# The output tails of tiles 0 to 3 moved behind the front part of the last segment, in a hybrid encoder block with expert retrieval

## The chip, the cores and the metric

One core of one Trainium2 chip runs the whole program. The metric is the time on the device in microseconds, the median of several runs of the same kernel.

## What is computed

One layer over 1024 tokens of width 1024, all in float32. Its last parts are what the change is about:

```
x = x + (g_gla * y_gla + g_swa * y_swa) @ w_out[i]                      # two token mixers, "front"
x = x + peer_ffn(rmsnorm(x, norm_ffn[i]), peer_wq[i], ...)              # 8 heads x 16 experts a token
ple_gate = jax.nn.sigmoid(rmsnorm(x, norm_ple[i]) @ w_ple_gate[i])      # the "tail", per token
x = x + ple_gate * (p[i] @ w_ple_proj[i])
return rmsnorm(x, norm_final)
```

`peer_ffn` projects each token to 8 heads x 256 (`w_q`), scores 128 keys for each half of a head, takes the best 16 of the 256 sums, and adds `gate * gelu(x . u[e]) * v[e]` for the 16 experts e of each head. u and v lie side by side in one table of 16384 rows of 8 KB.

## The kernel before, in words

**Rows.** Tokens go in 8 tiles of 128. A tile has 8 heads x 16 = 128 expert rows, 1024 in all. For each, POOL gathers 128 table rows of 8 KB by an indirect DMA (L546) into one of NS = 10 slots of `uv`; VectorE makes the dot product with u (L1299); ScalarE applies gelu and the gate (`weights`, L1039 and L1044); then v times its weight is added to the tile's sum either on VectorE (`add_row`, L1327) or on PE, as a matmul with a diagonal matrix into `ysum` (L784; ScalarE makes the diagonal, L1053). Which rows PE takes is fixed by `ON_PE`: 5 of 16 in tiles 0 and 1, 8 of 16 in tiles 2 to 5, 12 of 16 in tiles 6 and 7 (save the first 6 of a tile). A slot is free for the next gather when its row has been added.

**Steps.** Everything is laid out in steps from -65 to 521. Step n has the dots of rows 2n and 2n+1, for 0 <= n < 512; 64 steps make a tile. Besides the rows each engine does, in the order of its steps, the stages that `plan()` has put there; PE does a stage at its step, ScalarE and VectorE one step later. Every engine's program is in this one fixed order.

**Stages.** The front part of the layer goes by segments of 1, 1, 2, 2 and 2 tiles (`SEGS`); segment 3 is tiles 4 and 5, segment 4 tiles 6 and 7. A front begins with the 14 stages of `OPENING` (norm, transposes, and the first projections gk, gq, gr, sk, sv), goes on with `front_names`, and ends with its queries, wq0 to wq8: each projects one head (a weight piece of 1 MB, a `slab`, in a ring of three that SP fills: `next_weights`, L464), scores the keys of the head before, and lets VectorE find the 16 best (`largest`, L1149 to L1155). A front must be ready 12 steps ahead of its first tile's rows (`DUE`). For two tiles a piece is 16 matmuls of 128x256, which the trace shows as x32; a row of ysum is two of 128x512, shown as x4.

**Tails.** Five groups (`GROUPS`): tiles 0-1, 2-3, 4-5, 6 and 7, each with T0 (square sums), gn, T1 (normalize, transpose), pg0 to pg3 (four pieces, sigmoid), pp (projection of p, one piece), mx (combine, on VectorE) and T2 (last norm). x after the experts was stored to DRAM (`x2_d`), and the tail reads it back into bufA (L499), where fronts have their hT and x1. Before the change `HOST = {0: 3, 1: 4}` puts tail 0 among the queries of segment 3 and tail 1 among those of segment 4, by `closing(s)`: queries and tail stages in turn, two steps apart. For that, the input of segment 4 goes into bufC and is loaded after wq8 (the buffer `xs`), and ScalarE waits ahead of segment 4's `nx` for tail 0's T2 and ahead of its hT for tail 0's store. Where a segment hosts nothing, `closing` puts the opening of the next segment among the queries. Tails that no segment hosts follow in order, each stage two steps after the one before, and begin not before the fourth step after their last tile:

```python
            begin = max(found[-1][0] + 3, PER_TILE * (tiles[-1] + 1) + 4)
            for i, n in enumerate(TAIL):
                stand(q, n, begin + 2 * i)
```

On SP, `after_stage` at T0 waits for the output store of the tail before (`tail_out`), then loads x2, p (L502) and the gain (L503); at T2 it waits for VectorE and stores the output (L507). SP's program is in order, too.

Of the kernel before, what the change touches and what calls it, by code (L numbers as in the profile page):

```python
# [34 lines left out]
NSEG = len(SEGS)  # L35
# [39 lines left out]


GROUPS = ((0, 1), (2, 3), (4, 5), (6,), (7,))
HOST = {0: 3, 1: 4}
GUEST = {h: q for q, h in HOST.items()}
TAIL = ["T0", "gn", "T1", "pg0", "pg1", "pg2", "pg3", "pp", "mx", "T2"]  # L80
LAST_GROUP = len(GROUPS) - 1
# [27 lines left out]
def closing(s):  # L109

    wq = [(s, f"wq{j}") for j in range(2, NH + 1)]
    if s in GUEST:
        t = [(GUEST[s], n) for n in TAIL]
        return [t[0], wq[0], t[1], t[2], wq[1], t[3], wq[2], t[4], wq[3], t[5], wq[4], t[6], wq[5], t[7], wq[6], t[8],
                t[9]]
    if s + 1 == NSEG:
        return wq
    o = [(s + 1, n) for n in OPENING]
    return [wq[0], o[0], wq[1], o[1], wq[2], *o[2:4], wq[3], *o[4:6], wq[4], *o[6:8], wq[5], *o[8:10], wq[6], *o[10:]]
# [22 lines left out]
def plan():  # L142

    found = []

    def stand(of, n, step):
        at = {name: at for at, o, name in found if o == of}
        step = max(step, found[-1][0] if found else step, at.get(BEHIND.get(n), step - 1) + 1)
        found.append((step, of, n))

    for s in range(NSEG):
        names = front_names(s)
        if not s or s - 1 in GUEST:
            names = OPENING + names
        due = DUE[s]
        last = len(names) - 1
        begin = found[-1][0] + 1 if found else due - last
        for i, n in enumerate(names):
            stand(s, n, begin + i * (due - begin) // last)
        pace = 2 if s in GUEST else 1 if s else 0.5  # L160
        for i, (of, n) in enumerate(closing(s)):
            stand(of, n, due + math.ceil(pace * (i + 1)))
    for q, tiles in enumerate(GROUPS):
        if q == LAST_GROUP:

            stand(q, "pp", PER_TILE * NTILE - 16)
            stand(q, "gn", PER_TILE * NTILE - 14)
            for i, n in enumerate(n for n in TAIL if n not in ("pp", "gn")):
                stand(q, n, END + 2 + i)
        elif q not in HOST:  # L170
# [3 lines that stand above are left out]
    return found  # L174


PLAN = plan()
FIRST, LAST = PLAN[0][0], PLAN[-1][0] + 1
STEP_OF = {(s, n): at for at, s, n in PLAN}
# [37 lines left out]
USES_END, _n = {}, 0  # L217
# [12 lines left out]
VEC_ORDER, _n = {}, 0  # L230
# [13 lines left out]
def seg_of(i):  # L244
    return max(s for s in range(NSEG) if AT[s] <= i)
# [11 lines left out]
def build(nc, a, out):  # L257
    with ExitStack() as ctx:
# [6 lines left out]
        def sem(name):  # L265
            return ctx.enter_context(nc.semaphore(name))
# [116 lines left out]
        bank_full = sem("bank_full")  # L383
        emptied = sem("emptied")
        vec_step = sem("vec_step")
        vec_done = sem("vec_done")
# [9 lines left out]
        x1_out = sem("x1_out")  # L396
        gffn_in = sem("gffn_in")
        tile_set = sem("tile_set")
# [36 lines left out]
        WRITES = [sum(t > 1 for t in SEGS[:s]) for s in range(NSEG + 1)]  # L435

        SETS = [AT[s] + s for s in range(NSEG)] + [NTILE + NSEG]
# [6 lines left out]
        def last_batch(s):  # L444
            return 2 * SEGS[s] - 1
# [3 lines left out]
        @block.sync  # L449
        def _(sp):  # L450
            def later(t, s):
                return t[AT[s] + 1:AT[s] + SEGS[s]].rearrange("t p d -> p t d")

            def x_rows(s):
                return x_t[:, AT[s]:AT[s] + SEGS[s], :]

            loaded = Count()

            def next_weights():
                m = loaded.next() - 1  # L460
                _, name, _ = LOADS[m]
                if m >= RS:
                    sp.wait_ge(bank_full, LOADS[m - RS][2])
                sp.dma_start(slab[:, m % RS, :], a["slabs"][PIECES.index(name)]).then_inc(slab_in[m % RS], 16)  # L464

            def weights_for(n):

                while loaded.n < len(LOADS) and STEP_OF[LOADS[loaded.n][0]] <= n:
                    next_weights()

            def after_stage(at, s, n):

                if at == 1 and n == "bgs3":

                    sp.wait_ge(bank_full, USES_END[s, "bgs3"])
                    sp.dma_start(x1[:, 0:SEGS[s], :], x_rows(s)).then_inc(xres_in, 16)
                if at == 2 and n == "swo3":
                    sp.wait_ge(vec_done, VEC_ORDER[s, "swo3"])

                    sp.dma_start(g_ffn[0:1, :], a["g_ffn"].unsqueeze(0)).then_inc(gffn_in, 16)  # L480
                if at == 2 and n == "wo3" and SEGS[s] > 1:
                    sp.wait_ge(vec_done, VEC_ORDER[s, "wo3"])
                    sp.dma_start(later(x1_d, s), x1[:, 1:SEGS[s], :]).then_inc(x1_out, 16)
                if s + 1 < NSEG and at == 1 and n == (f"wq{NH}" if s in GUEST else "swo3"):
                    sp.wait_ge(bank_full, USES_END[s, n])
                    sp.dma_start(xs[s + 1][:, 0:SEGS[s + 1], :], x_rows(s + 1)).then_inc(x_in, 16)
                if at == 0 and n == ("pp" if s == LAST_GROUP else "T0"):
                    tiles_of = GROUPS[s]
                    t0, tt = tiles_of[0], len(tiles_of)
                    if s in HOST:  # L490
                        sp.wait_ge(x1_out, 16 * WRITES[HOST[s] + 1])
                        sp.wait_ge(tile_set, SETS[HOST[s] + 1])
                        sp.wait_ge(vec_done, VEC_ORDER[HOST[s], "rt"])
                    else:
                        sp.wait_ge(tail_out, 16 * s)
                    if s != LAST_GROUP:
                        for t in tiles_of:
                            sp.wait_ge(x2_out[t % 2], 16 * (t // 2 + 1))
                        sp.dma_start(x2[s][:, 0:tt, :], x2_d[t0:t0 + tt].rearrange("t p d -> p t d")).then_inc(x2_in, 16)  # L499
                    if s in HOST:  # L500
                        sp.wait_ge(bank_full, USES_END[HOST[s], f"va{last_batch(HOST[s])}"])
                    sp.dma_start(tpT[:, :, 0:tt * P], a["pT"][:, :, t0 * P:(t0 + tt) * P]).then_inc(tp_in, 16)  # L502
                    sp.dma_start(g_fin[0:1, :], a["g_fin"].unsqueeze(0)).then_inc(gfin_in, 16)  # L503
                if at == 2 and n == "T2":
                    sp.wait_ge(vec_done, VEC_ORDER[s, "T2"])
                    t0, tt = GROUPS[s][0], len(GROUPS[s])
                    sp.dma_start(out_t[:, t0:t0 + tt, :], x2[s][:, 0:tt, :]).then_inc(tail_out, 16)  # L507

            sp.dma_start(xs[0][:, 0:SEGS[0], :], x_rows(0)).then_inc(x_in, 16)
            for dst, src in firsts:  # L510
                sp.dma_start(dst, src).then_inc(first_in, 16)
            while loaded.n < RS:
                next_weights()
            for dst, src in consts:
                sp.dma_start(dst, src).then_inc(const_in, 16)
            for n in range(FIRST, LAST + 3):
                i, at = divmod(n + 5, PER_TILE)
                if at == 0 and i in MOVED:

                    sp.wait_ge(x1_out, 16 * WRITES[seg_of(i) + 1])  # L520
                    if i >= 2:
                        sp.wait_ge(x2_out[i % 2], 16 * (i // 2))
                    sp.dma_start(acc[:, i % 2, :], x1_d[i]).then_inc(acc_in[i % 2], 16)
                i, at = divmod(n - 3, PER_TILE)
                if at == 0 and 1 <= i < NTILE:
                    sp.wait_ge(x2_done, i)
                    sp.dma_start(x2_d[i - 1], acc[:, (i - 1) % 2, :]).then_inc(x2_out[(i - 1) % 2], 16)
                for at in range(3):
                    for s, name in AT_STEP.get(n - at, []):
                        after_stage(at, s, name)  # L530
                weights_for(n + 2)
            assert loaded.n == len(LOADS)
            sp.wait_ge(tail_out, 16 * len(GROUPS))
# [907 lines left out]
```

## Time and profile before

| | |
|---|---|
| median of 3 runs | 3489.82 us (3489.47 to 3491.05) |
| the profiled execution | 3499.62 us, span 3497.7 us |
| PE busy | 2812.3 us (80%) |
| VectorE (DVE) busy | 2545.7 us (73%) |
| ScalarE (ACT) busy | 1408.8 us (40%) |
| GpSimd (POOL) busy | 1295.0 us (37%) |
| DMA | 1368.16 MB, mean 391 GB/s |
| mean granted TensorE clock | 0.896 of 2.4 GHz |

Busy shares are averages over all steps. PE is the busiest engine, and the DMA queues move 391 GB/s over the whole span; the rate of a stretch, beside its busy engines, tells what bounds it there.

### The profile page before, as it was taken

How to read it: one execution, taken by the hardware profiler on the slowest of the kernel's cores; microseconds unless marked ns; L12 is line 12 of the kernel's file. 1: busy time of each engine (PE TensorE's matmuls, PEld its weight loads, DVE VectorE, ACT ScalarE, POOL GpSimd, SP SyncE). 2: the span in 40 equal slices, each digit the busy share in tenths (PEclk: the TensorE clock that was granted, in tenths of full speed). 3: DMA queues.
4: the chain of work that ended last, by engine and by line, in shares of the span. 5: the costliest groups of instructions: out<-in, count | busy, mean ns of one | idle time of the engine just before them, and what ended most of it. 6: DMA issues, size and time to landing. Idle time of an engine off the chain costs nothing.

```text
span 3497.7 us, 35411 instructions
## 1 busy us (share of the span) xinstructions
PE 2812.3 (80%) x11212; PEld 1908.0 (55%) x11212; DVE 2545.7 (73%) x5362; ACT 1408.8 (40%) x3573; POOL 1295.0 (37%) x1028
## 2 busy tenths in 40 slices
PE   8879878987887997776876969988796887758675
PEld 7867666755565864443543637655474644224223
DVE  0147658797878878888777896788778885776664
ACT  2325433535424343444333443444434434434332
POOL 0012223343433334544444343344344443554441
PEclk9999889988898999987987989999898998978787
DMA  6579989999999999999999999999999999999995
GB/s 241 199 292 419 397 353 421 421 415 394 374 388 421 356 399 421 421 419 411 421 421 396 407 403 421 421 421 421 391 413 420 415 388 413 408 421 422 421 421 217
DMA packets 193631, 1368.16 MB, mean 391 GB/s; under 512 B 22155, under 2 KB 24075, under 8 KB 29734
## 3 DMA queue, kind: packets, MB, share of 16 engines
q0 software_dynamic: 147456, 1073.81, 74.5%
q1 hardware_dynamic: 45990, 292.09, 21.0%
q8 instruction: 91, 1.49, 0.2%
q14 instruction: 94, 0.77, 0.1%
HBM read 1356.38 MB, written 9.44 MB: 390 GB/s over the span
## 4 chain that ended last, share of the span: by engine, by line
PE 40%; DMA 31%; DVE 13%; issue 7%; ACT 6%; POOL 2%; DVEq 0%; POOLq 0%; SPq 0%; ACTq 0%
DMA uv<-in_uv,idx 26%; PE bank L589 14%; PE bank L599 11%; PE ysum L784 9%; DVE acc L1327 4%; DMA slab<-in_slabs 3%; DVE uv L1299 3%; POOL uv L546 2%; PE bank L656 1%; DVE lidx L1155 1%; ACT bufX L860 1%; DVE vals L1152 1%; DVE bufE L1149 1%; PE bank L578 1%; ACT dots L1044 1%
## 5 line engine op out<-in xcount | busy, mean ns | idle before, releaser
L546 POOL DMA_INDIRECT uv<-in_uv,idx x1024 | 1294.8, 1264 | 2146.1 <-PE ysum L784 966.7
L1299 DVE SCALAR_TENSOR_TENSOR uv<-uv,hbuf 128x1024 f32<-128x1024 f32 x1024 | 1246.3, 1222 | 448.0 <-DMA uv<-in_uv,idx 423.2
L784 PE MATMUL ysum<-uv,diag 128*128 128x512 f32 x2004 | 1065.1, 673 | 425.3 <-ACT diag L1053 418.4
L784 PEld LDWEIGHTS ysum<-uv,diag 128*128 128x128 f32 x2004 | 405.7, 212 | 939.6 <-ACT diag L1053 515.3
L1327 DVE SCALAR_TENSOR_TENSOR acc<-uv,dots,acc 128x1024 f32<-128x1024 f32 x523 | 669.1, 1279 | 87.7 <-ACT dots L1044 78.6
L1039 ACT ACTIVATE dots<-dots 128x2 f32<-128x2 f32 x512 | 103.0, 201 | 1028.2 <-DVE uv L1299 1025.8
L589 PE MATMUL bank<-bufA,slab 128*128 128x256 f32 (+1 forms) x2400 | 448.0, 347 | 13.8 <-DMA slab<-in_slabs 13.7
L589 PEld LDWEIGHTS bank<-bufA,slab 128*128 128x128 f32 x2400 | 399.0, 198 | 88.9 <-issue 31.8
L599 PE MATMUL bank<-slab,bufA 128*128 128x256 f32 x1408 | 317.0, 384 | 8.8 <-DMA slab<-in_slabs 4.9
L599 PEld LDWEIGHTS bank<-slab,bufA 128*128 128x128 f32 x1408 | 269.6, 193 | 63.6 <-issue 17.6
L589 PE MATMUL bank<-bufC,slab 128*128 128x256 f32 (+1 forms) x1280 | 242.7, 351 | 17.5 <-ACT bufA L846 10.7
L1044 ACT ACTIVATE dots<-dots,gexp 128x1 f32<-128x1 f32 x1024 | 245.8, 287 | 20.6
L589 PEld LDWEIGHTS bank<-bufC,slab 128*128 128x128 f32 x1280 | 215.8, 202 | 57.4 <-issue 30.3
L1039 ACT ACT_TABLE_LOAD x161 | 206.6, 1283 | 2.8
L1053 ACT ACTIVATE diag<-ident,dots 128x128 f32<-128x128 f32 x501 | 193.1, 395 | 17.4 <-PE ysum L784 11.5
L817 ACT ACTIVATE bufE<-bank 128x512 f32<-128x512 f32 (+1 forms) x146 | 75.3, 523 | 283.8 <-PE bank L589 245.2
L599 PE MATMUL bank<-slab,bufC 128*128 128x256 f32 x512 | 120.6, 397 | 6.1 <-DVEq L1226 5.5
L599 PE MATMUL bank<-slab,bufQ 128*128 128x256 f32 x512 | 119.8, 394 | 5.9 <-DMA slab<-in_slabs 5.2
L589 PE MATMUL bank<-bufQ,slab 128*128 128x256 f32 (+1 forms) x640 | 118.3, 345 | 6.1 <-DMA slab<-in_slabs 6.0
L589 PE MATMUL bank<-bufB,slab 128*128 128x256 f32 (+1 forms) x640 | 119.5, 347 | 0.0
L599 PEld LDWEIGHTS bank<-slab,bufC 128*128 128x128 f32 x512 | 102.1, 200 | 29.6 <-DVEq L1226 7.5
L599 PEld LDWEIGHTS bank<-slab,bufQ 128*128 128x128 f32 x512 | 101.5, 199 | 30.1 <-DMA slab<-in_slabs 7.6
(158 smaller groups left out, 2327.0 us busy)
## 6 DMA issues: line engine op xcount, KB each, us to landing
slab<-in_slabs SPq DMA_DIRECT2D x255, 1024.0 KB
uv<-in_uv,idx POOLq DMA_INDIRECT x1024
x_d<-acc SPq DMA_DIRECT2D x7, 512.0 KB, 8.2
bufA<-in_x SPq DMA_DIRECT2D x3, 1024.0 KB
bufA<-x_d SPq DMA_DIRECT2D x3, 1024.0 KB, 11.8
out<-bufA SPq DMA_DIRECT2D x3, 1024.0 KB
bufQ<-in_x SPq DMA_DIRECT2D x2, 1024.0 KB, 10.0
x_d<-bufA SPq DMA_DIRECT2D x3, 512.0 KB, 5.4
```

The source lines that it names most:

```text
L546: nc.gpsimd.indirect_dma_start(out=uv[:, at % NS, :], out_offset=None, in_=a["uv"], in_offset=bass.IndirectOffsetOnAxis(ap=idx[:, g % 4, k ...
L578: m = nc.tensor.transpose(b[:, c0:c0 + P], src[:, t, (f + g) * P:(f + g) * P + P], ident[:])
L589: m = mm(o, w[:, k, g * P:g * P + P], src(k), start=(k == 0), stop=(k == KT - 1))
L599: m = mm(b[:, c0:c0 + PW], src[:, k, t * P:t * P + P], w[:, k, :], start=(k == 0), stop=(k == KT - 1))
L656: m = mm(b[:, :, q], of[:, t, g * HD:g * HD + HD], pT[:, :, q], start=True, stop=True)
L784: ins = mm(ysum[:, c, :], diag[:, m % DS, :], uv[:, at % NS, D + c * 512:D + c * 512 + 512], start=(m == first), stop=(m == last))
L817: fn(dst, src, kw.pop("func", ACT.Copy), **kw).then_inc(emptied, 1)
L1039: fn(part, part, ACT.Gelu_apprx_tanh).then_inc(gelu_done, 1)
L1044: m = fn(dots[:, g % 3, k:k + 1], dots[:, g % 3, k:k + 1], ACT.Copy, scale=gexp[:, g % 4, k:k + 1])
L1053: fn(diag[:, m % DS, :], ident[:], ACT.Copy, scale=dots[:, g % 3, k:k + 1]).then_inc(diag_done, 1)
L1299: v.scalar_tensor_tensor(out=row, in0=row, scalar=1.0, in1=hbuf[:, i % HB, :], op0=ALU.mult, op1=ALU.mult, accum_out=dots[:, g % 3, k:k + ...
L1327: v.scalar_tensor_tensor(out=row, in0=uv[:, at % NS, D:2 * D], scalar=dots[:, g % 3, k:k + 1], in1=row, op0=ALU.mult, op1=ALU.add).then_in ...
```

## The change

`HOST` becomes empty, so that no segment hosts a tail. By the rules of `plan()` this moves the stages of steps 243 to 447:

| stages | steps before | steps after |
|---|---|---|
| segment 3, wq2 to wq8 | 246 to 272 | 243 to 259 |
| tail 0 | 244 to 276 | 387 to 405 |
| segment 4, nx to sv (opening) | 277 to 295 | 244 to 263 |
| segment 4, ga to wq0 | 296 to 368 | 264 to 367 |
| segment 4, wq1 to wq8 | 370 to 400 | 370 to 384 |
| tail 1 | 372 to 404 | 408 to 426 |
| tail 2 | 407 to 425 | 429 to 447 |
| tail 3 | 452 to 470 | 452 to 470 |

A second edit gives segment 4's closing the pace of two steps a stage. On SP the first tail keeps the waits that hosted tails had, now against segment 4. No instruction of the computation is added or taken away.

```diff
-HOST = {0: 3, 1: 4}
+HOST = {}
...
-        pace = 2 if s in GUEST else 1 if s else 0.5
+        pace = 2 if s in GUEST or s == NSEG - 1 else 1 if s else 0.5
...
-                    if s in HOST:
-                        sp.wait_ge(x1_out, 16 * WRITES[HOST[s] + 1])
-                        sp.wait_ge(tile_set, SETS[HOST[s] + 1])
-                        sp.wait_ge(vec_done, VEC_ORDER[HOST[s], "rt"])
+                    host = HOST.get(s, NSEG - 1)
+                    if s in HOST or s == 0:
+
+                        sp.wait_ge(x1_out, 16 * WRITES[host + 1])
+                        sp.wait_ge(tile_set, SETS[host + 1])
+                        sp.wait_ge(vec_done, VEC_ORDER[host, "rt"])
...
-                    if s in HOST:
-                        sp.wait_ge(bank_full, USES_END[HOST[s], f"va{last_batch(HOST[s])}"])
+                    if s in HOST or s == 0:
+                        sp.wait_ge(bank_full, USES_END[host, f"va{last_batch(host)}"])
```

PE from segment 3's wq6 on, before. L589 on bufC is a query's piece, L747 its key scores, L599 on bufQ a piece of tail 0, L771 its pp, L784 the rows of ysum, L578 on bufC the transposes of segment 4:

```order
L589 MATMUL bank<-bufC,slab 128x256 x16
L747 MATMUL bank<-subk,bufE 128x128 x4
L784 MATMUL ysum<-uv,diag 128x512 x4
L771 MATMUL bank<-slab,bufX 128x512 x8
L784 MATMUL ysum<-uv,diag 128x512 x4
L747 MATMUL bank<-subk,bufE 128x128 x4
L784 MATMUL ysum<-uv,diag 128x512 x14
L578 MATMUL bank<-ident,bufC 128x128 x8
```

The same engine among segment 3's last queries, after (lines stand two further down, so L591 is L589 and L601 is L599; on bufA they are segment 4's opening pieces):

```order
L591 MATMUL bank<-bufC,slab 128x256 x16
L749 MATMUL bank<-subk,bufE 128x128 x4
L786 MATMUL ysum<-uv,diag 128x512 x2
L591 MATMUL bank<-bufA,slab 128x256 x16
L786 MATMUL ysum<-uv,diag 128x512 x2
L591 MATMUL bank<-bufA,slab 128x256 x16
L786 MATMUL ysum<-uv,diag 128x512 x2
L591 MATMUL bank<-bufC,slab 128x256 x16
L749 MATMUL bank<-subk,bufE 128x128 x4
L786 MATMUL ysum<-uv,diag 128x512 x2
L601 MATMUL bank<-slab,bufA 128x256 x32
L749 MATMUL bank<-subk,bufE 128x128 x4
```

Between two big pieces there is now one row of ysum, where two rows stood before (x2 instead of x4), and the pieces are of queries and opening in turn.

SP from the store of tile 5's sum (L529) on, after:

```order
L529 DMA x_d<-acc 128x1024
L501 DMA bufA<-x_d 128x2x1024
L504 DMA bufX<-in_pT 128x2x256
L505 DMA bufX<-in_g_fin 1x1024
L464 DMA slab<-in_slabs 128x2048 x5
L509 DMA out<-bufA 128x2x1024
L501 DMA bufA<-x_d 128x2x1024
L504 DMA bufX<-in_pT 128x2x256
L505 DMA bufX<-in_g_fin 1x1024
L464 DMA slab<-in_slabs 128x2048 x5
L509 DMA out<-bufA 128x2x1024
L501 DMA bufA<-x_d 128x2x1024
```

Output store and the next tail's load on bufA now follow each other twice with two-tile tails on both sides, 0 to 1 and 1 to 2; before, only 1 to 2 did.

## Rows read from the trace of the kernel before

**Rows 1.** The page: gathers in the queue table, slabs in the issue table
```profile
q0 software_dynamic: 147456, 1073.81, 74.5%
...
slab<-in_slabs SPq DMA_DIRECT2D x255, 1024.0 KB
```

**Rows 2.** Windows of L1299 alone; x counts its records, two a dot
```profile
0.00:1064.00 1064.00, 273.42 (x448) 0.91 0.90 360
0.00:1848.00 1848.00, 587.45 (x961) 0.91 0.94 381
...
0.00:2887.00 2887.00, 998.33 (x1633) 0.91 0.96 392
```

**Rows 3.** Windows, all engines: us, busy (records), granted clock, DMA share, GB/s
```profile
core 0: us, PE busy (x) PEld busy (x) DVE busy (x) ACT busy (x) POOL busy (x), PEclk, DMA share, GB/s
529.00:690.00 161.00, 145.58 (x662) 114.57 (x663) 128.58 (x287) 64.77 (x151) 56.71 (x46) 0.94 1.01 421
1064.00:1123.00 59.00, 51.58 (x216) 39.59 (x214) 53.09 (x161) 23.59 (x51) 20.81 (x19) 0.94 1.01 421
1123.00:1239.00 116.00, 103.80 (x451) 84.94 (x452) 100.80 (x288) 39.95 (x94) 38.90 (x31) 0.94 0.94 373
1239.00:1294.00 55.00, 50.07 (x186) 32.39 (x185) 36.06 (x64) 26.94 (x59) 18.76 (x17) 0.97 0.96 385
1294.00:1848.00 554.00, 428.18 (x1516) 271.01 (x1515) 447.67 (x829) 226.04 (x617) 261.46 (x194) 0.89 1.01 419
1848.00:2094.00 246.00, 184.58 (x613) 115.86 (x611) 217.37 (x567) 98.12 (x237) 100.30 (x78) 0.85 0.98 401
2094.00:2446.00 352.00, 318.06 (x1279) 221.80 (x1279) 265.81 (x498) 157.32 (x398) 141.93 (x115) 0.95 1.01 421
2446.00:2544.00 98.00, 78.31 (x285) 49.93 (x284) 75.33 (x143) 42.46 (x121) 36.56 (x29) 0.86 0.96 391
2544.00:2842.00 298.00, 256.32 (x948) 178.04 (x947) 241.40 (x593) 121.88 (x298) 118.95 (x95) 0.93 1.01 417
2842.00:2887.00 45.00, 32.38 (x73) 13.69 (x71) 41.06 (x95) 20.81 (x55) 22.73 (x18) 0.87 0.90 363
2887.00:2940.00 53.00, 32.12 (x95) 17.46 (x96) 28.88 (x59) 25.05 (x62) 17.60 (x15) 0.81 1.00 407
2940.00:2987.00 47.00, 47.00 (x159) 29.86 (x158) 29.29 (x58) 22.63 (x53) 19.56 (x16) 1.00 1.01 420
2987.00:3030.00 43.00, 28.84 (x57) 11.75 (x55) 35.48 (x62) 18.07 (x48) 24.62 (x19) 0.88 0.98 396
3030.00:3247.00 217.00, 146.20 (x307) 64.99 (x308) 154.56 (x290) 85.65 (x231) 99.81 (x81) 0.83 1.01 421
```

**Rows 4.** PE in order of time, segment 3's opening: start us, us, what
```profile
1164.78 1.88 PE L784 MATMUL ysum<-uv,diag 128*128 128x512 f32 x4
1166.49 7.07 PE L589 MATMUL bank<-bufC,slab 128*128 128x256 f32 x32
1173.40 1.05 PE L747 MATMUL bank<-subk,bufE 128*128 128x128 f32 x8
```

**Rows 5.** The chain of waits through one `largest` of two tiles: start us, us
```profile
2830.16 0.79 DVE vals L1152 x4
...
2835.56 1.23 DVE uv L1299 x2
```

**Rows 6.** Windows of VectorE alone, steps 368 to 376
```profile
2645.00:2701.00 56.00, 43.73 (x125) 0.88 1.01 419
```

**Rows 7.** SP, ACT, PE and POOL in order of time, tail 1 to tail 2
```profile
2879.91 0.39 SPq L507 DMA_DIRECT2D out<-bufA  x1
2891.21 0.37 SPq L499 DMA_DIRECT2D bufA<-x_d  x1
...
2903.04 1.06 ACT L824 ACTIVATE bufQ<-bufA 128x1024 f32<-128x1024 f32 x1 [14.85 <-DMA bufA<-x_d]
...
2907.32 6.10 PE L784 MATMUL ysum<-uv,diag 128*128 128x512 f32 x8 [20.78 <-ACT diag L1053]
...
2911.37 1.01 POOL L546 DMA_INDIRECT uv<-in_uv,idx  x1 [21.18 <-PE ysum L784]
```

**Rows 8.** Window of PE alone behind that stall: busy, granted clock
```profile
2907.00:2913.00 6.00, 5.68 (x8) 0.57 1.00 414
```

## Prediction

> **What bounds the kernel now.** I read the sliced rates of the page first, then the windows, then chain, timelines and waits inside the poor windows. The page gives 1,073.81 MB of gathers, so 1.049 MB for each of 1,024 [rows 1], and about as much for each slab. Wherever the queues are full the windows show 421 GB/s, for hundreds of microseconds on end [rows 3]. So a gather or a slab costs 1.049 MB / 421 GB/s = 2.49 us, and the time after step 0 is bytes over 421 plus what is **lost** where a window is below 421: its length x (1 - rate / 421). The change moves no byte in or out: every slab, gather and tail transfer is still there once. It can only change the losses, and only from step 243 on.
>
> To turn times into steps I count dots, two a step (each leaves two records): 448 records before 1064 us is step 112, 961 before 1848 is step 240, 1633 before 2887 is step 408 [rows 2]. The losses from step 240 on, from the windows [rows 3]:
> - 1848 to 2094, segment 3's queries with tail 0 among them: 246 x 20/421 = 11.7 us
> - 2094 to 2446, segment 4's opening and front: 0
> - 2446 to 2544, the end of that front: 98 x 30/421 = 7.0
> - 2544 to 2842 and 2842 to 2887, segment 4's queries with tail 1: 2.8 + 6.2
> - 2887 to 3030, the change from tail 1 to tail 2 and tail 2 itself: 1.8 + 0.1 + 2.6
> - 3030 to 3247, tail 3: 0
> Together 32.2 us. The change replaces these.
>
> **Term A, the opening of segment 4 among segment 3's queries: 0 before, 26.9 us after.** The fourteen opening pieces now stand at one a step (steps 244 to 263), with wq2 to wq8 between them, where tail 0's thin pieces stood; the old opening had 1.45 steps a piece, without queries. The trace has this layout once, for segment 3 among segment 2's queries: 1123 to 1239 us lost 116 x 48/421 = 13.2 us, and the `ga` part behind it, 1239 to 1294, lost 55 x 36/421 = 4.7 [rows 3]. There PE runs piece upon piece without a gap [rows 4]: 7.0 us a piece, 0.9 for the key scores, 1.72 for a row of ysum (1.88 with the overlap). From step 250 to 263 PE has 13 pieces x 7.0 + 4 x 0.9 = 94.6 us besides its rows. In tile 1, with 5 of 16 rows on PE, it had 14 x 0.625 x 1.72 = 15.1 more, 110 us. In tile 3, with 8 of 16, it has 14 x 1 x 1.72 = 24.1, 119 us. The transfers of those steps are 28 gathers and 13 slabs, 41 x 2.49 = 102 us. So PE is the bound in both, by 8 us then and 17 now. I add the difference, 9.0, to the measured 13.2 + 4.7. The bounds are 0 (the opening of segment 2 among segment 1's queries, 529 to 690 us, ran at 421 throughout [rows 3]) and 34 (if the `ga` loss doubles also). I stay near the window that has the same two-tile pieces.
>
> **Term B, the front of segment 4 at two steps a piece: 7.0 before, 2.6 after.** Segment 3's front, at that pace, lost 554 x 2/421 = 2.6 us [rows 3]. Bounds 0 and 7.
>
> **Term C, the queries of segment 4 at two steps a piece instead of four: 4 us.** One `largest` of two tiles takes VectorE 2835.56 - 2830.16 = 5.4 us [rows 5]. VectorE was busy 43.73 us in steps 368 to 376, with two of them [rows 6]. Now four stand in eight steps: 43.7 + 10.8 = 54.5 us, against 16 gathers and 4 slabs, 20 x 2.49 = 49.8. Over 14 steps it falls behind by 14/8 x 4.7 = 8 us. Ten gather slots are a cushion (no loss in the similar 1064 to 1123, VectorE busy 53.09 of 59 [rows 3, 6]), so I take half; bounds 0 and 8. The old losses with tail 1, 9.0 us, go with it.
>
> **Term D, tails 0, 1 and 2 in a row: 4.5 before for tail 2 alone, 11.6 after.** At a change of tails bufA is one buffer for both: the output of one is stored (issued at 2879.91), SP waits for it until 2891.21, loads the next, and ScalarE, which also makes all weights, stands 14.85 us until 2903.04. VectorE and PE stand with it (PE idle 20.78), and POOL issues nothing from 2890.2 to 2911.37 [rows 7]. The gathers already queued cover nearly all of it: 1.8 us lost. The combination (`pp`, `mx`) at the end costs 2.6 [rows 3]. The change makes two such passages, 0 to 1 and 1 to 2, at the same distance of three steps; the one from 2 to 3 has five steps, some 30 us, for the 23 from the store's issue to the landing (2879.91 to 2903.04), and costs nothing. Tail 0 begins with the read of old rows behind the store of tile 5, which I price at 0 (bound 1.8). So 2.6 + 2 x (1.8 + 0.1 + 2.6) = 11.6. PE can make up a stall: 21 steps have 31.5 rows x 1.72 = 54 us, four pieces of 7.0 = 28, some 12 of small work, 94 us, and with a stall of 20.8 that is 115, under 49 transfers x 2.49 = 123.
>
> Edits with one answer: x for segment 4 is loaded into bufQ behind swo3 as for other segments, on SP, with nothing waiting; nothing, since its 2.5 us of transfer stood there before too. The waits of ScalarE on tail 0's T2 and its store ahead of segment 4 go; no loss stood at them (2094 on is at 421), so nothing returns. SP's new waits for tail 0 are on work long done, save the store of tile 5; the slabs queued behind them are wanted six steps later.
>
> **The sum.** After: 26.9 + 2.6 + 4 + 11.6 = 45.1; before 32.2; so +12.9 us. The profiled execution took 3,499.62 us, 9.8 above the median of 3,489.82; the difference is applied to the median: 3,489.8 + 12.9 = 3,502.7.
>
> **TensorE's clock.** In the stall above the granted clock fell: 2907 to 2913 us shows 0.57, so mostly the level of 1.2 GHz [rows 8], after 20.78 us idle, and eight ysum matmuls took 6.10 us [rows 7] where 2.4 GHz gives 2 x 1.72 = 3.4. The 2.7 us are already in the 1.8 lost there, since PE can catch up. The Trainium skill (TensorE: Matmul & The Clock Gate, HAM oscillation) warns that every wait for data puts PE back to the low clock and that this is paid each time, not once. That speaks against a change which adds two such waits: by it alone the sum would be 2 x 2.7 = 5 us higher.
>
> **Rivals.**
> 1. *Faster: the dense opening costs nothing.* It would go as among segment 1's queries, at 421 throughout [rows 3]. For: VectorE has 1 row a step in tile 3 where it had 1.375 in tile 1, and ScalarE's weights come sooner. Against: PE without a gap [rows 4]. It decides if PE keeps within the 102 us, with its backlog made up by queued gathers. Then 0 + 2.6 + 0 + 11.6 = 14.2, that is -18 us: 3,472; with C at 4, 3,476. Chance 0.15.
> 2. *No difference.* The added ysum rows are covered by the relief of VectorE and the `ga` loss of 4.7 does not return: 13.2 + 2.6 + 4 + 11.6 = 31.4, -1 us: 3,489. This also takes in that tails cost the same wherever they stand. Chance 0.2.
> 3. *Much slower: the tails compound.* Each stall meets queues that haven't filled since the last, and PE, full in 2940 to 2987 (47.00 of 47 [rows 3]), cannot make it up. Then each passage costs up to what the worst tail window lost, 6.2 more: 3 x 6.2 = 19 on top: 3,521. The page's rule on the clock belongs here. Against: PE's 115 us within 123. Chance 0.2.
> That the change doesn't do what it says is excluded by the order of instructions, shown above.
>
> **Numbers.** Forecast 0.45, with its own range from 3,493 (A at the measured 18) to 3,514 (A 34, C 8). About 0.2% (7 us) is what a measurement of this kernel can tell. Of the forecast nine tenths are slower by more, all of rival 3; rival 1 is faster; the rest and rival 2 for the most part within. Slower 0.6, same 0.23, faster 0.17. The range leaves out most of rival 1 and the end of rival 3: 3,480 to 3,522.
>
> **What would show it.** In the changed profile: A, rates well below 421 for some 120 us behind 1870 us with PE busy throughout; B, 421 from about 2010 to 2550; C, a small dip behind step 376 with VectorE nearly full; D, three equal passages, two with ScalarE idle some 15 us on bufA and a POOL gap of 21. I am wrong in A if that opening runs at 421, and wrong in D if losses grow from tail to tail.

## The result

The changed kernel takes 3517.45 us (3514.87 to 3520.65, 6 runs), the kernel before 3490.75 us (3489.47 to 3503.66, 6 runs, the three of the table above among them). The ratio is 1.0072, with a 95% interval of 1.0059 to 1.0085: 25 us slower by the ratio, 26.7 by the medians, where 12.9 were forecast. Built again and run on another occasion it gave 1.0075 (1.0058 to 1.0092).

The windows of the changed kernel, cut at steps 244, 248, 256, 264, 272, 368, 376, 384, 392, 400, 408, 416, 424, 432 and 472. The columns are window and length, busy time of PE, PEld, DVE, ACT and POOL with their records, granted clock, DMA share, GB/s:

```profile
1870.00:1902.00 32.00, 28.44 (x123) 20.94 (x121) 30.95 (x127) 13.31 (x30) 7.99 (x8) 1.00 1.01 416
1902.00:1965.00 63.00, 53.73 (x221) 41.18 (x222) 48.89 (x158) 18.22 (x54) 18.88 (x15) 0.95 0.92 343
1965.00:2021.00 56.00, 54.03 (x242) 44.13 (x241) 47.99 (x129) 23.66 (x45) 20.50 (x16) 1.00 0.98 378
2021.00:2078.00 57.00, 52.07 (x190) 34.05 (x189) 35.70 (x62) 26.43 (x58) 17.71 (x16) 0.94 0.93 369
2078.00:2632.00 554.00, 425.78 (x1508) 268.65 (x1507) 448.09 (x826) 224.80 (x617) 251.48 (x193) 0.88 1.01 421
2632.00:2688.00 56.00, 51.37 (x213) 37.86 (x212) 49.22 (x158) 18.03 (x48) 21.78 (x18) 1.00 1.01 421
2688.00:2742.00 54.00, 45.06 (x171) 30.14 (x169) 52.92 (x188) 14.98 (x44) 18.46 (x16) 0.94 0.87 340
2742.00:2796.00 54.00, 12.14 (x22) 4.88 (x22) 41.35 (x97) 14.55 (x41) 17.00 (x12) 0.59 0.83 317
2796.00:2843.00 47.00, 44.91 (x164) 29.43 (x163) 28.80 (x57) 26.35 (x60) 19.34 (x18) 1.00 1.01 419
2843.00:2888.00 45.00, 38.42 (x101) 19.71 (x100) 35.93 (x63) 22.30 (x54) 25.31 (x18) 0.92 0.96 387
2888.00:2938.00 50.00, 27.98 (x76) 14.00 (x75) 28.06 (x57) 22.97 (x56) 15.96 (x15) 0.76 1.01 417
2938.00:2986.00 48.00, 48.00 (x169) 31.74 (x168) 29.73 (x58) 24.22 (x52) 16.93 (x16) 1.00 0.97 393
2986.00:3043.00 57.00, 29.92 (x63) 12.60 (x62) 35.92 (x63) 26.13 (x62) 19.82 (x17) 0.79 1.00 406
3043.00:3268.00 225.00, 179.50 (x479) 94.16 (x478) 161.04 (x296) 108.64 (x265) 105.03 (x83) 0.86 1.01 419
```

The loss of a window is again its length x (1 - rate / 421). By groups of steps:

| steps | what stands there now | lost before | forecast | lost after |
|---|---|---|---|---|
| 240 to 280 | A: queries of 3 with the opening of 4 (four windows from 1870, steps 244 to 272; the steps on either side run at 421 or above) | 11.7 | 26.9 | 0.4 + 11.7 + 5.7 + 7.0 = 24.8 |
| 280 to 368 | B: front of 4 (2078 to 2632, from step 272 on) | 7.0 | 2.6 | 0 |
| 368 to 392 | C: queries of 4, start of tail 0 (2632 to 2796) | see below | 4 | 0 + 10.4 + 13.3 = 23.7 |
| 392 to 472 | D: the rest of tails 0, 1, 2 and tail 3 | | 11.6 | 0.2 + 3.6 + 0.5 + 3.2 + 2.0 + 1.1 = 10.6 |

Steps 368 to 472 together lost 13.5 us before (2.8 + 6.2 + 1.8 + 0.1 + 2.6, [rows 3]; the window with the 2.8 begins at step 352, so part of it is the front's) and 34.3 now. All in all 59.1 us against 32.2, so +26.9, and the medians are 26.7 apart. That the two agree to 0.2 us is luck: term A alone differs by 3 us between two executions of the changed kernel (below). The two profiled executions themselves are only 20.8 us apart (3520.39 and 3499.62): in steps 0 to 64, which no edit touches, the changed kernel's lost 492 x 11/421 = 12.9 us and that of before 497 x 17/421 = 20.1. The windows for this, of the changed kernel:

```profile
244.00:736.00 492.00, 427.13 (x2297) 339.60 (x2296) 363.45 (x768) 213.47 (x506) 151.88 (x125) 0.93 0.99 410
```

and of the kernel before:

```profile
245.00:742.00 497.00, 429.49 (x2291) 341.99 (x2291) 362.62 (x767) 213.41 (x505) 152.69 (x125) 0.92 0.98 404
```

**Where term C went.** Steps 376 to 384 are the window from 2688 to 2742: VectorE is busy 52.92 of 54 us, and the queues are down to 340 GB/s. POOL, which issues the gathers, waits most of that time for a slot to come free behind VectorE's rows (us in total, times, longest):

```profile
POOL uv L548 <- DVE acc L1329: 33.7, 8, 8.1
```

SP, in order of time, of the changed kernel:

```profile
2649.08 39.13 SPq L464 DMA_DIRECT2D slab<-in_slabs  x4
2764.36 0.33 SPq L529 DMA_DIRECT2D x_d<-acc  x1
2764.88 0.38 SPq L501 DMA_DIRECT2D bufA<-x_d  x1
...
2767.34 1.48 SPq L464 DMA_DIRECT2D slab<-in_slabs  x3
```

Between 2688 and 2764 SP issues nothing. The query slabs are all asked for by then; those of tail 0 stand in SP's program behind its wait for tile 5's sum (L529). Before, tail 1's slabs came between those of the queries, and SP had some to issue up to 2742:

```profile
2652.17 90.09 SPq L464 DMA_DIRECT2D slab<-in_slabs  x6
2767.81 0.33 SPq L527 DMA_DIRECT2D x_d<-acc  x1
```

So in the changed kernel the queues had hardly more than gathers, two a step, 2 x 2.49 = 5.0 us, in steps that VectorE makes 6.75 us long (54 us at 340 GB/s are 43.6 us of transfers, 17.5 of them). The stretch behind it falls in two:

```profile
2742.00:2765.00 23.00, 0.05 (x1) 0.00 (x0) 22.18 (x57) 2.53 (x10) 8.68 (x6) 0.57 0.75 277
2765.00:2795.00 30.00, 11.09 (x18) 4.43 (x19) 18.17 (x40) 11.04 (x29) 7.32 (x7) 0.59 0.89 346
```

Up to 2765 VectorE is still full (22.18 of 23 us), and 23 x 144/421 = 7.9 us are lost. Then comes the read of tail 0, and 30 x 75/421 = 5.3 are lost while ScalarE waits for it. ScalarE and PE, changed kernel:

```profile
2779.58 1.06 ACT L826 ACTIVATE bufQ<-bufA 128x1024 f32<-128x1024 f32 x1 [12.16 <-DMA bufA<-x_d]
```
```profile
2783.91 1.19 PE L786 MATMUL ysum<-uv,diag 128*128 128x512 f32 x1 [41.85 <-ACT diag L1055]
```

ScalarE stands 12.16 us until the read has landed. PE stands 41.85 us, the read being only the last part of it: the first six rows of tile 6 are VectorE's, and the last query has only its scores on PE.

### The profile page after: what moved, and what is told of

Read it like the earlier page. It is cut to its first block, busy times and chain, and to the rows that moved or that the text cites. A ratio compares the mean times of both kernels' runs of the same rounds, so it can differ in the third digit from the quotient of the medians.

```text
span 3518.5 us, 35411 instructions
## 1 busy us (share of the span) xinstructions
PE 2804.8 (80%) x11212; PEld 1903.3 (54%) x11212; DVE 2549.3 (72%) x5362; ACT 1408.2 (40%) x3573; POOL 1286.3 (37%) x1028
## 4 chain that ended last, share of the span: by engine, by line
PE 41%; DMA 31%; DVE 13%; ACT 7%; issue 7%; POOL 1%; DVEq 0%; SPq 0%; POOLq 0%; ACTq 0%
DMA uv<-in_uv,idx 24%; PE bank L591 14%; PE bank L601 12%; PE ysum L786 10%; DMA slab<-in_slabs 4%; DVE acc L1329 4%; DVE uv L1301 2%; POOL uv L548 1%; DMA bufA<-x_d 1%; DVE lidx L1157 1%; PE bank L658 1%; ACT bufX L862 1%; DVE vals L1154 1%; DMA out<-bufA 1%; DVE bufE L1151 1%
## 5 line engine op out<-in xcount | busy, mean ns | idle before, releaser
L591 PE MATMUL bank<-bufA,slab 128*128 128x256 f32 (+1 forms) x2400 | 451.0, 349 | 16.9 <-DMA slab<-in_slabs 16.9
L591 PEld LDWEIGHTS bank<-bufA,slab 128*128 128x128 f32 x2400 | 401.3, 199 | 95.5 <-issue 32.8
L601 PE MATMUL bank<-slab,bufA 128*128 128x256 f32 x1408 | 318.0, 385 | 10.8 <-DMA slab<-in_slabs 7.3
L601 PEld LDWEIGHTS bank<-slab,bufA 128*128 128x128 f32 x1408 | 270.0, 193 | 65.0 <-issue 16.4
L591 PE MATMUL bank<-bufC,slab 128*128 128x256 f32 (+1 forms) x1280 | 245.3, 353 | 22.1 <-ACT bufA L848 17.6
L591 PEld LDWEIGHTS bank<-bufC,slab 128*128 128x128 f32 x1280 | 217.6, 203 | 63.3 <-issue 38.7
L601 PE MATMUL bank<-slab,bufC 128*128 128x256 f32 x512 | 122.7, 401 | 13.2 <-DVEq L1228 12.6
L601 PEld LDWEIGHTS bank<-slab,bufC 128*128 128x128 f32 x512 | 103.6, 204 | 38.0 <-DVEq L1228 15.4
L591 PE MATMUL bank<-bufQ,slab 128*128 128x256 f32 (+1 forms) x640 | 116.8, 341 | 5.7 <-DMA slab<-in_slabs 5.7
L591 PE MATMUL bank<-bufB,slab 128*128 128x256 f32 (+1 forms) x640 | 118.2, 344 | 0.0
L601 PE MATMUL bank<-slab,bufQ 128*128 128x256 f32 x512 | 116.3, 386 | 0.7 <-ACT bufQ L848 0.7
L591 PEld LDWEIGHTS bank<-bufB,slab 128*128 128x128 f32 x640 | 105.5, 196 | 20.1 <-issue 10.1
## 6 DMA issues: line engine op xcount, KB each, us to landing
bufA<-x_d SPq DMA_DIRECT2D x3, 1024.0 KB, 11.6
```

The source lines that it names most:

```text
L591: m = mm(o, w[:, k, g * P:g * P + P], src(k), start=(k == 0), stop=(k == KT - 1))
L601: m = mm(b[:, c0:c0 + PW], src[:, k, t * P:t * P + P], w[:, k, :], start=(k == 0), stop=(k == KT - 1))
```

## The experiments

All ratios are to the kernel before, run on the same chip in turns; one per mille is 3.5 us. The changed kernel stands at 1.0072 and 1.0075, measured apart from most of the runs below, so the time of a run is told from its time only where the intervals of the two ratios lie apart (1.0059 to 1.0085 and 1.0058 to 1.0092 for the changed kernel). Losses are of one profiled execution each. Line numbers of edited kernels are up to three further down.

**The changed kernel again.**

> The changed kernel again, on the same chip as the two others: 20 to 30 us above the kernel before, 24.7 us lost in steps 240 to 280 and 24 in steps 376 to 392 within 3 each, if these losses belong to the order of work and not to one execution.

1.0075. Its windows of the two stretches, steps 240 to 280 and 376 to 392:

```profile
1847.00:2122.00 275.00, 255.81 (x1025) 186.69 (x1025) 217.29 (x572) 103.77 (x251) 98.54 (x80) 0.96 0.98 388
2685.00:2793.00 108.00, 58.45 (x202) 37.30 (x202) 94.22 (x285) 29.10 (x85) 35.12 (x28) 0.76 0.85 329
```

275 x 33/421 = 21.6 and 108 x 92/421 = 23.6 us. Both losses belong to the order of work. For term A, 3 us under the 24.8 above, that shows how far one execution can be from another.

**Half of the change: tail 0 stays where it was.**

```diff
-HOST = {}
+HOST = {0: 3}
```

> Half of the change: HOST = {0: 3}. Tail 0 stays among segment 3's queries and segment 4's opening stays behind it; tail 1 goes behind segment 4's two-step queries. My sum: 11.7 + 7.0 as in the kernel before (tail 0, front 4), 24 for the queries and the start of the tail behind them, 7 for tails 1 and 2: 50 against 32, so 14 to 20 us above the kernel before, that is 5 to 11 faster than the changed kernel. If the dense opening carried all of the loss, this would be within 3 us of before.

1.0047 (1.0034 to 1.0060), 16 us above before, in the range.

```profile
1845.00:2094.00 249.00, 187.50 (x616) 116.75 (x616) 218.54 (x568) 98.94 (x239) 101.06 (x79) 0.84 0.98 398
2703.00:2809.00 106.00, 53.61 (x194) 33.70 (x193) 93.62 (x284) 28.62 (x83) 34.84 (x28) 0.77 0.89 346
```

Steps 240 to 280 lose 249 x 23/421 = 13.6 us, much as before the change (11.7), and steps 376 to 392 106 x 75/421 = 18.9. So the larger part of the 25 us is there without the dense opening, and moving tail 0 as well adds about 9 (the two intervals just touch): the dense opening, less what the front gains by starting earlier.

**The opening spread, 1.5 steps a stage.**

```diff
-        pace = 2 if s in GUEST or s == NSEG - 1 else 1 if s else 0.5
+        pace = 2 if s == NSEG - 1 else 1.5 if s == NSEG - 2 else 1 if s else 0.5
```

> The changed kernel with segment 4's opening and segment 3's queries spread at 1.5 steps a stage instead of one (steps 243 to 274). Theory PE: the opening's 25 us come from PE having 119 us of work for 102 us of transfers; spread over half as many steps again PE has about 12 us less work than the transfers take and the loss falls to 3 to 10: 15 to 22 us faster than the changed kernel. Rival: the loss comes with any opening among two-tile queries (order of stages, not density): less than 8 us faster.

1.0026 (1.0013 to 1.0039), 9 us above before and some 16 under the changed kernel, in the range.

```profile
1845.00:2097.00 252.00, 229.92 (x879) 164.00 (x878) 212.54 (x562) 97.73 (x242) 104.29 (x80) 0.94 1.01 416
2097.00:2423.00 326.00, 255.65 (x970) 161.07 (x968) 268.83 (x512) 135.83 (x376) 141.85 (x113) 0.90 1.00 410
```

The opening's loss falls from 22 to 25 us to 252 x 5/421 = 3.0. The front behind it, now in fewer steps, loses 8.5 where it had lost nothing. It is the density of the opening that costs, since the order of the stages is the same.

**Fewer of tile 3's rows on PE.**

```diff
-ON_PE = [SOME, SOME, ODD, ODD, ODD, ODD, MOST, MOST]
+ON_PE = [SOME, SOME, ODD, SOME, ODD, ODD, MOST, MOST]
```

> The changed kernel with 5 of 16 instead of 8 of 16 of tile 3's rows on PE (steps 192 to 256), the others on VectorE. In steps 250 to 256 PE has 0.375 x 1.72 = 0.65 us a step less, VectorE 0.375 x 1.28 = 0.5 more. Theory PE (the dense opening is bound by PE): the loss of steps 240 to 264 falls from 17.6 us to 11 to 15. Rival V (bound by VectorE there): it rises, to 19 to 24. Over the whole kernel within 8 us of the changed kernel.

1.0074 (1.0055 to 1.0093), as the changed kernel.

```profile
1844.00:2123.00 279.00, 246.80 (x1000) 183.73 (x999) 227.11 (x580) 102.83 (x244) 97.49 (x82) 0.94 0.96 384
```

279 x 37/421 = 24.5 us in steps 240 to 280: the loss neither fell nor rose. The edit reaches rows up to step 256, so steps 240 to 264, of which the expectation speaks, are the closer look, first of this run, then of the changed kernel:

```profile
1844.00:2018.00 174.00, 151.35 (x647) 120.65 (x646) 154.01 (x449) 61.86 (x143) 58.36 (x48) 0.94 0.95 379
1846.00:2020.00 174.00, 159.13 (x677) 123.23 (x676) 145.03 (x442) 64.13 (x151) 58.06 (x48) 0.98 0.97 378
```

PE has 8 us less to do and VectorE 9 more; the stretch is as long and loses 17.4 us instead of 17.8. Neither theory holds as it was put. Since the stretch begins with VectorE and ScalarE ahead of the transposes and goes on with PE without a gap, both may have a share; no run here tells them apart.

**Segment 4's queries four steps apart.**

```diff
-        pace = 2 if s in GUEST or s == NSEG - 1 else 1 if s else 0.5
+        pace = 4 if s == NSEG - 1 else 1 if s else 0.5
```

> The changed kernel with segment 4's queries four steps apart instead of two (wq8 at step 398, tails 0 to 2 at 401 to 461). The changed kernel stands 25 us above the kernel before. Theory V: two-step queries make VectorE the bound, which costs 18 us of transfer time by step 387, and with the gather queue empty the wait for tail 0's read costs 6 more. By V the dips below 421 GB/s from step 376 to 392 go nearly whole: 18 to 24 us faster than the changed kernel, 1 to 7 us above the kernel before. Rival P: PE, or the tails in a row in tiles 6 and 7, make the loss; then it only moves to a later step, and the time stays within 8 us of the changed kernel's (17 us or more above before).

1.0035 (1.0022 to 1.0048), 12 us above before and 13 under the changed kernel: between the two theories.

```profile
2683.00:2778.00 95.00, 66.34 (x219) 43.16 (x220) 88.76 (x250) 26.69 (x80) 40.33 (x31) 0.84 0.98 390
```

Steps 376 to 392 lose 95 x 31/421 = 7.0 us instead of 24, so 17 go, but VectorE is still busy 88.76 of 95 us, and a slab each fourth step does not fill the queues. Before the change the queries stood as far apart, with tail 1's slabs in between, and lost nearly nothing. The tails, now later, lose more than in the changed kernel, 469 x 12/421 = 13.4 us in steps 392 to 472 instead of 10.6:

```profile
2778.00:3247.00 469.00, 359.37 (x1036) 197.05 (x1035) 324.63 (x648) 222.39 (x536) 194.61 (x159) 0.89 1.00 409
```

**More of tile 5's rows on PE.**

```diff
-ON_PE = [SOME, SOME, ODD, ODD, ODD, ODD, MOST, MOST]
+ON_PE = [SOME, SOME, ODD, ODD, ODD, MOST, MOST, MOST]
```

> The changed kernel with 12 of 16 instead of 8 of 16 of tile 5's rows on PE (steps 320 to 384). VectorE is relieved of 0.5 x 1.28 = 0.64 us a step, 10 us over steps 368 to 384, PE loaded with 0.86 more a step. Theory V (the two-step queries are bound by VectorE, 53.67 us busy of 55 in the changed kernel's steps 376 to 384): the loss of steps 376 to 392, 23.8 us, falls to 8 to 16; the time 6 to 14 us under the changed kernel, unless the front loses on PE. Rival P (PE there): the loss rises to over 28.

1.0056 (1.0037 to 1.0075), 20 us above before.

```profile
2685.00:2786.00 101.00, 65.29 (x237) 42.03 (x236) 87.71 (x278) 31.09 (x89) 31.00 (x29) 0.81 0.92 364
```

101 x 57/421 = 13.7 us in steps 376 to 392, 10 less, as theory V had it. No stage has moved, PE has more to do, and the loss falls: VectorE was the bound there. In the whole time it is 5 us, which the intervals of the two don't tell from nothing.

**Tail 0's read early.** `after_stage` of tail 0's T0 is called ten steps ahead, before the store of tile 5's sum, and left out at its old place (EARLY = 10; `...` where lines are cut):

```diff
-                if at == 0 and n == ("pp" if s == LAST_GROUP else "T0"):
+                if at == 0 and n == ("pp" if s == LAST_GROUP else "T0") and (s or early):
...
+                if n + EARLY == STEP_OF[0, "T0"]:
+                    after_stage(0, 0, "T0", True)
                 for at in range(3):
                     for s, name in AT_STEP.get(n - at, []):
                         after_stage(at, s, name)
```

> The changed kernel with tail 0's read of x2, p and gain issued ten steps earlier on SP (at step 377), ahead of the store of tile 5's sum. Theory V: only ScalarE's wait of 12 us for the read goes, and with it the 6 us that were lost in it; 3 to 8 us faster than the changed kernel. Rival S: the read behind the store is the cause of all that was lost from step 384 on: 13 us or more faster.

1.0063 (1.0048 to 1.0077): 3 us under the changed kernel, not told from it. Steps 376 to 392:

```profile
2695.00:2796.00 101.00, 56.35 (x198) 34.78 (x196) 93.44 (x283) 29.13 (x85) 36.95 (x30) 0.83 0.89 349
```

101 x 72/421 = 17.3 us, 6 less, as expected from the wait that is gone: ScalarE no longer waits for this read. But the steps behind, 392 to 472, lost more in this execution, the slowest of its six, 478 x 16/421 = 18.2 us instead of 10.6:

```profile
2796.00:3274.00 478.00, 367.48 (x1037) 202.07 (x1038) 317.39 (x586) 229.13 (x542) 198.54 (x160) 0.87 0.99 405
```

Rival S, the read as the cause of 13 us or more, is out.

**Tail 0's read and slabs early.** In addition:

```diff
-                weights_for(n + 2)
+                weights_for(n + (14 if STEP_OF[0, "T0"] - EARLY <= n < STEP_OF[0, "T0"] else 2))
```

> The changed kernel with tail 0's read at SP step 377, and the slabs of tail 0 asked for up to 14 steps ahead from there to step 387, so that SP no longer holds them behind its wait for tile 5's sum. Theory Q: the loss of steps 376 to 392 is so large because the queues have nothing but gathers, 2.49 us x 2 a step for 6.9 us of VectorE; three slabs and the read moved in there fill 8 to 10 us of it: the loss falls from 23.8 to 9 to 15. Rival: gathers alone decide (their slots come free at VectorE's pace, and the work moved was not missing later): under 4 us gained.

1.0042 (1.0023 to 1.0061), 15 us above before, some 10 under the changed kernel. SP here, and then in the run with the early read alone:

```profile
2661.82 0.38 SPq L502 DMA_DIRECT2D bufA<-x_d  x1
...
2674.00 56.17 SPq L465 DMA_DIRECT2D slab<-in_slabs  x5
```
```profile
2679.77 15.92 SPq L465 DMA_DIRECT2D slab<-in_slabs  x2
2771.31 0.33 SPq L530 DMA_DIRECT2D x_d<-acc  x1
2771.68 1.81 SPq L465 DMA_DIRECT2D slab<-in_slabs  x3
```

The window of steps 376 to 392, whole and in its two halves:

```profile
2689.00:2785.00 96.00, 55.52 (x196) 34.49 (x195) 93.71 (x283) 29.41 (x85) 34.95 (x28) 0.80 0.92 366
2689.00:2742.00 53.00, 42.80 (x175) 29.60 (x173) 51.82 (x180) 14.96 (x44) 18.43 (x16) 0.99 1.01 419
2742.00:2785.00 43.00, 12.71 (x22) 4.89 (x22) 41.88 (x105) 14.45 (x41) 16.53 (x12) 0.58 0.81 302
```

SP issues slabs up to 2730, three more than with the early read alone. The window loses 96 x 55/421 = 12.5 us instead of 23.7; 6 of these 11 us had gone with the early read, the slabs add 5. The halves say more. In steps 376 to 384 VectorE is as full as it was (51.82 of 53 us), and the queues are full too: 0.3 us lost instead of 10.4. There the missing thing was transfers to do meanwhile. In steps 384 to 392, with VectorE full (41.88 of 43) and the slabs used up, 43 x 119/421 = 12.2 us are lost, nearly as before (13.3).

**Three repairs together:** the opening at 1.5, 12 of 16 of tile 5's rows on PE, and the early read and slabs.

> The changed kernel with three repairs at once: the opening of segment 4 at 1.5 steps a stage, 12 of 16 of tile 5's rows on PE, and tail 0's read and slabs early. Each theory adds up: opening 25 to 8, steps 376 to 392 24 to 3, tails in a row 10 as now. 25 us above before, less 17 and 21: 13 us below to 2 above the kernel before. If it stays over 5 above, tails behind the last front cost by themselves.

0.9994 (0.9982 to 1.0006): the kernel before's time, 27 us under the changed kernel.

```profile
1840.00:2092.00 252.00, 229.87 (x879) 164.02 (x878) 213.32 (x563) 98.74 (x242) 99.09 (x80) 0.94 1.01 416
2092.00:2612.00 520.00, 440.05 (x1574) 275.86 (x1573) 389.36 (x746) 220.98 (x603) 215.85 (x177) 0.92 1.00 411
2666.00:2759.00 93.00, 67.36 (x243) 43.31 (x242) 88.05 (x279) 31.48 (x89) 31.97 (x30) 0.85 0.99 402
2759.00:3230.00 471.00, 367.65 (x1043) 201.37 (x1042) 319.76 (x588) 230.75 (x546) 200.95 (x163) 0.88 1.00 413
```

3.0 + 12.4 + 4.2 + 8.9 = 28.5 us, where the changed kernel has 59.1 and the kernel before 32.2. From step 368 on it loses 13.1 us, as the kernel before (13.5): with the repairs, tails behind the last front cost no more than tails among the queries. What 12 of 16 of tile 5's rows on PE would do to the kernel before was not run.

**Six steps from tail to tail instead of three**, on top of these:

```diff
-            begin = max(found[-1][0] + 3, PER_TILE * (tiles[-1] + 1) + 4)
+            begin = max(found[-1][0] + (3 if q == 0 else 6), PER_TILE * (tiles[-1] + 1) + 4)
```

> The three repairs of the last run of the series before (opening at 1.5, 12 of 16 rows of tile 5 on PE, early read and slabs), and six instead of three steps between one tail's T2 and the next one's T0. That kernel lost 8.2 + 0.8 us in steps 392 to 472. Theory D: the passage from tail to tail costs its wait (ScalarE stands until bufA is stored and read again, some 23 us, three steps are 17); with six steps the wait is gone and the loss falls to 3 to 6: 3 to 5 us faster. Rival: the loss stands at pp and mx, in the tails themselves: unchanged within 1 us.

0.9998 (0.9988 to 1.0009), no difference. ScalarE's waits for bufA were 39.3 us in three places in the kernel with the three repairs; here the list has no such wait. The loss has not fallen with them:

```profile
2769.00:3244.00 475.00, 371.34 (x1031) 202.97 (x1030) 315.39 (x584) 222.69 (x536) 206.84 (x162) 0.88 1.00 408
```

475 x 13/421 = 14.7 us against 8.9. So the waits of ScalarE from tail to tail, up to 16.6 us, cost nothing that returns when they go. Where the tails lose their 9 to 15 us, in pp and mx as the rival has it or elsewhere, stays open.

**Queries three steps apart, instead of tile 5's rows.**

```diff
-        pace = 2 if s in GUEST or s == NSEG - 1 else 1 if s else 0.5
+        pace = 3 if s == NSEG - 1 else 1.5 if s == NSEG - 2 else 1 if s else 0.5
```

> As that one, but tile 5's rows as in the changed kernel and segment 4's queries three steps apart instead. VectorE then has 5.46 + 0.7 + 5.4/3 - 0.7 = about 6.3 us a step for 5 + 0.8 of transfers, so steps 370 to 392 lose some 22 x 0.5 less the slabs moved early: 2 to 8 us. No loss in the front by added rows on PE (5.9 in steps 336 to 368 there). 0 to 6 us faster than the kernel before.

1.0000 (0.9990 to 1.0011).

```profile
2621.00:2772.00 151.00, 116.91 (x415) 77.57 (x413) 137.10 (x407) 40.17 (x123) 60.65 (x48) 0.90 1.01 415
2772.00:3240.00 468.00, 363.48 (x960) 191.86 (x960) 322.89 (x617) 224.81 (x540) 193.29 (x158) 0.87 0.99 402
```

The queries lose 2.2 us, as expected; the tails behind them 21.1, which nothing I had put down foresaw, and which no run explains. No version here is clearly faster than the kernel before.

## Why it came out so

**The way is right, half the size is missing, and the range held by luck.** The kernel got slower by 26.7 us and not by 12.9. The measured 3517.45 us lie above the forecast's own range, which ended at 3,514. They lie inside the whole range, 3,480 to 3,522, because that had been widened for rival 3, tails that compound, and that is not what happened. By terms, A was 2.1 us too high, B 2.6 and D 1.0, and C with the start of tail 0 was 19.7 too low: errors of the other sign hid part of the miss. Rivals 1 and 2, a free opening and no difference, are out.

**The frame held.** The time moves with the losses below 421 GB/s: +26.9 us by windows, +26.7 by medians. In the runs the changes of time followed the losses within some 5 us.

**Term A, right in size, not in its derivation.** 24.8 and 21.6 us against 26.9, and the spread opening took all but 3 of it away. But the sum was put as 17.9 measured plus 9.0 for PE's rows in tile 3, and taking rows off PE up to step 256, 8 us of its work, changed nothing. The twin stretch gave 17.9 of the 21.6 to 24.8; what the other 4 to 7 us are stays open, and that the 9.0 came near them is luck.

**Term B, right:** 0 where 2.6 were forecast and 7.0 stood before.

**Term C failed, and it is the miss of the whole:** 4 us with bounds of 0 and 8, measured 23.7 together with the start of tail 0, which had been priced at 0. The VectorE side was right: 54.5 us for eight steps, and steps 376 to 384 took 54. The other side was wrong, in three places. First, I set against it "16 gathers and 4 slabs, 20 x 2.49 = 49.8". A slab is asked for ahead of its use, so from step 376 on little but gathers was left, 43.6 us of transfers for 54, and SP's program held back the slabs of tail 0, which could have filled the queues: 10.4 us. I had even said of these that "the slabs queued behind them are wanted six steps later", and so taken the wait as free: nobody waited for the slabs, but the queues did. Second, the sum ended with the fourteen steps of the queries, while VectorE stayed full behind step 384, up to 2765 us: 7.9. Third, the read of tail 0, put at 0 with a bound of 1.8, stands where the queues have run low: 5.3. The halving for the cushion of ten slots was no help either, since POOL stood 33.7 of the 54 us waiting for VectorE to free a slot. What the runs show: in steps 376 to 392 the relief of VectorE takes away 10 us, the early read 6, the slabs with it 5 more (in the first half of the stretch all but 0.3 of the 10.4), queries apart 17. In the whole time only queries apart are clear of the changed kernel's interval; that of the early slabs, 1.0023 to 1.0061, just touches it.

**Term D, right as a sum:** 10.6 against 11.6, and the losses did not grow from tail to tail, so rival 3 is out. The two passages came as described, ScalarE and PE standing at each:

```profile
2908.12 1.06 ACT L826 ACTIVATE bufQ<-bufA 128x1024 f32<-128x1024 f32 x1 [16.70 <-DMA bufA<-x_d]
2912.40 3.78 PE L786 MATMUL ysum<-uv,diag 128*128 128x512 f32 x4 [19.61 <-ACT diag L1055]
3038.89 5.47 PE L786 MATMUL ysum<-uv,diag 128*128 128x512 f32 x8 [21.50 <-ACT diag L1055]
```

But they are not what costs: without ScalarE's waits the loss stayed. (The 49 transfers set against PE's 115 us are 122, not 123, which changes nothing.)

**TensorE's clock.** From 2742 to 2796 us the granted clock was 0.59, mostly the 1.2 GHz level, with PE idle for 41.85 of these 54 us, and in the window of the passage from 2888 on it was 0.76. The Trainium skill (TensorE: Matmul & The Clock Gate, HAM oscillation) says that each wait for data is paid with a slow restart; the trace agrees on the clock. What the restarts cost in time no run here tells. In the kernel with six steps between tails PE's longest waits, 18.05 and 21.45 us, are gone, but the granted clock of steps 392 to 472 is 0.88 with them and without.

**What the old order gave.** Tail pieces are PE work and transfers with little for VectorE; queries of two tiles are 5.4 us of VectorE each. One between the other, the tail's slabs moved while VectorE was the bound, and the queues stayed at 419 of 421 [rows 6]. Put apart, the queries leave the queues with too little, and the 7.0 us that the front of segment 4 gained are less than what that and the dense opening cost.

## What to carry to other kernels

Where transfers bound a kernel, ask of each stretch that another engine bounds which transfers are left to issue in it, by the issuing queue's own program and not by where the data are used; a wait in that queue that delays nobody can still leave the channel idle. Look past the last step of the crowded stage, too, for how long its engine stays full. A stage moved away takes its transfers along, so price a move by both stretches. A stretch of the same trace with the same layout gives most of the price of a dense passage; what is added to it from one engine's work needs a test of its own. And where a range holds because of room left for something that didn't come, count that as a miss.

## What was not expected of the hardware

The executions of the two kernels differed by 7 us in steps 0 to 64 (12.9 and 20.1 us lost), where the order of work is the same in both; a single profiled execution of this kernel is no finer measure than that.
